# Three reorderings in an eight-core transformer block: two residuals sooner, a finer wait for the cumulated sums, earlier weight loads

### What is the reference?

```python
h    = rmsnorm(x, norm_mix_pre);  proj = h @ w_in
g    = log_sigmoid(g_lr @ gla_gate_w2 + b) / 16        # cumulated over the tokens
o    = concat[GLA(q, k, v, g) * silu(r), DSA(q, k, v, top-256 keys by indexer score)]
x    = x + rmsnorm(o @ w_out, norm_mix_post)
x    = x + rmsnorm(relu(rmsnorm(x, norm_ffn_pre) @ w_ff1)**2 @ w_ff2, norm_ffn_post)
```

### Which lines change?

- ScalarE writes the high part of XN0 before the gate parts and that of DQ0 where XN0's was; GpSimd writes DQ0's low part directly after XN0's, while VectorE sums the scores, and XN1's where DQ0's was.
- In `cum_sums` the first group of matmuls waits for the gates alone, the second for the first sums of GpSimd, the rest for all of them; before, the first waited for the first sums and the others for all.
- GpSimd rotates the far half of the keys before the weighting of block 1, writes WO0's low part before the own rows (`own_gla`), and takes over WO3's low part from VectorE. The loads of F1_0b and F1_1b stand earlier in the queue, and VectorE does three feed-forward chunks, not two, before the residual.

```diff
-for _n in ("IQ", "KG", "WO3"):
+for _n in ("IQ", "KG"):
     LOW_ON[_n] = "V"
...
             sp.dma_start(w_fpost[:], t_in["w_fpost"].to_broadcast([P, D])).then_inc(q["fpost_in"], 16)
+            load(CHUNKS[FF_FIRST + 1])
             sp.wait_ge(q["gv_ready"], 1)
             load("WO3")
             sp.wait_ge(q["s_ready"], 1)
             load(CHUNKS[FF_FIRST + 2])
-            load(CHUNKS[FF_FIRST + 1])
+            load(CHUNKS[FF_FIRST + 3])
             sp.wait_ge(q["o_t_ready"], 1)
             load(CHUNKS[FF_FIRST + 6])
-            for i in (3, 4, 5, 7):
+            for i in (4, 5, 7):
...
-                    pe.wait_ge(q["later_ready"], min(i, 1) + 1)
+                    if i == 0:
+                        pe.wait_ge(q["g_ready"], 2)
+                    else:
+                        pe.wait_ge(q["later_ready"], min(i, 2))
...
                 dsa_keys(p)
+            act.wait_ge(q["ku_ready"], NB)
+            high("XN0")
             act.wait_ge(q["u_nat"], 2)
...
-            high("XN0")
+            high("DQ0")
...
             gate_ln(1)
-            high("DQ0")
             high("XN1")
...
             low("XN0")
+            low("DQ0")
...
-            low("DQ0")
+            low("XN1")
             weigh(6)
             weigh(5)
-            low("XN1")
             weigh(4)
             low("DQ1")
             weigh(3)
             weigh(2)
             low("XN2")
+            rotate_keys(4)
             weigh(1)
...
             weigh(0)
-            rotate_keys(4)
             rotate_keys(0)
+            low("WO0")
...
-            low("WO0")
             low("WO1")
             low("WO2")
+            low("WO3")
...
             mix_low(1, 6)
-            low("WO3")
...
-            low_upto(FF_FIRST + 1)
+            low_upto(FF_FIRST + 2)
```

### What does the profiler show before the change?

How to read it: one execution, slowest core, us unless ns; L and a number is a source line. 1 busy time by engine, 2 the same in 40 slices (tenths; PEclk the granted TensorE clock), 3 DMA queues, 4 the chain that set the end, 5 groups by cost and what they waited for, 6 DMA issues and landing times.

```text
span 272.0 us, 3669 instructions; the slowest of 8 cores (269.6 to 272.0 us)
## 1 busy us (share of the span) xinstructions
PE 253.1 (93%) x1396; PEld 216.5 (80%) x1396; DVE 215.9 (79%) x294; ACT 179.4 (66%) x240; POOL 82.4 (30%) x71
## 2 busy tenths in 40 slices
PE   0799999999899999999999999999999998999891
PEld 0799999989799999755778788888888886878680
DVE  1369989969999999999594787999986778777833
ACT  3689835979284443177669587969876776877811
POOL 0000012733869789993517950000000000000000
PEclk9999999999999999999999999999999999999997
DMA  6999864122056475998404495979999999999002
GB/s 158 281 335 330 295 239 190 49 75 83 0 138 229 176 248 218 313 313 301 155 0 155 167 311 188 294 296 286 331 336 325 357 336 352 340 351 341 29 1 78
DMA packets 10015, 61.21 MB, mean 225 GB/s; under 512 B 1114, under 2 KB 1548, under 8 KB 3468
## 3 DMA queue, kind: packets, MB, share of 16 engines
q1 hardware_dynamic: 9996, 60.97, 67.5%
HBM read 60.44 MB, written 0.52 MB: 224 GB/s over the span
## 4 chain that ended last, share of the span: by engine, by line
PE 49%; DMA 18%; DVE 18%; ACT 10%; issue 2%; POOL 1%; DVEq 0%; SPq 0%; ACTq 0%; POOLq 0%
DMA raw<-in_F_6b 11%; PE ps L397 9%; PE ps L399 9%; PE ps L398 8%; DVE ring_lo L1291 6%; DMA raw<-in_F_3b 5%; PE ps L419 5%; PE ps L442 4%; PE ps L444 4%; ACT ring_hi L831 3%; PE ps L451 3%; DMA raw<-in_XT 2%; PE ps L550 2%; DVE prob L1455 2%; DVE scores L1409 2%
## 5 line engine op out<-in xcount | busy, mean ns | idle before, releaser
L831 ACT CAST ring_hi<-raw 128x2048 fp32r<-128x2048 f32 x29 | 55.1, 1910 | 15.1 <-DMA raw<-in_XN 3.4
L1291 DVE TENSOR_TENSOR ring_lo<-raw,ring_hi 128x2048 fp32r<-128x2048 f32 x21 | 47.7, 2288 | 9.5 <-ACT ring_hi L831 9.5
L1423 DVE TENSOR_SCALAR_CACHE_REDUCE junk<-scores,key 128x1024 bf16<-128x1024 f32 x32 | 40.9, 1279 | 1.1
L1163 POOL TENSOR_TENSOR ring_lo<-raw,ring_hi 128x2048 fp32r<-128x2048 f32 x8 | 36.8, 4615 | 1.2 <-DVE ik_d L1381 1.2
L1291 DVE TENSOR_TENSOR more_lo<-raw,more_hi 128x2048 fp32r<-128x2048 f32 x12 | 27.2, 2287 | 4.4 <-ACT more_hi L831 4.4
L442 PE MATMUL ps<-ring_hi,xt_hi 128*128 128x340 f32 x64 | 21.5, 340 | 8.7 <-ACT xt_hi L839 8.7
L831 ACT CAST more_hi<-raw 128x2048 fp32r<-128x2048 f32 x12 | 22.6, 1910 | 3.8 <-DMA raw<-in_F_5b 2.1
L397 PE MATMUL ps<-ring_hi,xt_hi 128*128 128x256 f32 (+1 forms) x80 | 23.9, 299 | 0.0
L399 PE MATMUL ps<-ring_hi,xt_lo 128*128 128x256 f32 (+1 forms) x80 | 23.5, 293 | 0.0
L398 PE MATMUL ps<-ring_lo,xt_hi 128*128 128x256 f32 (+1 forms) x80 | 23.5, 293 | 0.0
L444 PE MATMUL ps<-ring_lo,xt_hi 128*128 128x340 f32 x64 | 21.2, 336 | 0.0
(11 more groups left out here) (284 smaller groups left out, 661.0 us busy)
## 6 DMA issues: line engine op xcount, KB each, us to landing
raw<-in_XN SPq DMA_DIRECT2D x3, 1024.0 KB, 6.1
raw<-in_WO SPq DMA_DIRECT2D x3, 1024.0 KB, 7.1
raw<-in_XT SPq DMA_DIRECT2D x2, 1024.0 KB, 15.0
raw<-in_DQ SPq DMA_DIRECT2D x2, 1024.0 KB, 6.1
w_gr<-in_GR SPq DMA_DIRECT2D x2, 1024.0 KB, 8.4
w_gv<-in_GV SPq DMA_DIRECT2D x2, 1024.0 KB, 9.2
raw<-in_F_0a SPq DMA_DIRECT2D x2, 1024.0 KB, 11.8
raw<-in_F_0b SPq DMA_DIRECT2D x2, 1024.0 KB, 6.4
```

The source lines that it names most:

```text
L831: act.copy(split_of(n)[0], raw_of(n)).then_inc(q["w_hi"], 1)
L1163: pool.tensor_tensor(lo, raw_of(n), hi.bitcast(F32), ALU.subtract).then_inc(q["low_g"], 1)
L1291: dve.tensor_tensor(lo, raw_of(n), hi.bitcast(F32), ALU.subtract).then_inc(q["low_v"], 1)
L1423: link(dve.tensor_scalar(junk[:], scores[:], thr, None, ALU.is_ge, ALU.add, accum_out=count[:]))
```

### How fast was the old version?

| what | value |
|---|---|
| time, median of 3 runs | 274.57 us (273.17 to 275.63) |
| the profiled execution | 273.77 us, its span 272.0 us (cores 269.6 to 272.0) |
| granted TensorE clock, each core | 0.994 to 0.999 |
| busy share of the span | PE 93%, VectorE 79%, ScalarE 66%, GpSimd 30% |
| moved by DMA | 61.21 MB, mean 225 GB/s |

### Did it help?

New time over old: 1.0119, so slower.

| | before | after |
|---|---|---|
| time, median of 6 runs | 274.54 us | 278.1 us |
| ratio to before, 95% interval | 1 | 1.0119 (1.0081 to 1.0158) |
| profiled execution | 273.77 us, span 272.0 us | 278.08 us, span 276.4 us |
| spans of the 8 cores | 269.6 to 272.0 us | 272.8 to 276.4 us |
| granted TensorE clock, each core | 0.994 to 0.999 | 0.982 to 0.993 |

A forecast was written before the change was run, and what follows sets the result against it. TensorE was taken as the bound, so only its waits could be saved: 2.0 + 0.2 - 1.0, about 1.2 us, and a little for steadier DMA, giving 272.9 us, between 270.8 and 275.2 us.

The forecast's parts named there:

- the hold: Indexer's scores: GpSimd's DQ0 low part, about 57.1 to 61.7 us, holds VectorE up; about 1.3 us stays in the chain.
- its twin: Second such product of the scores, at 59.88 us before; forecast to end near 62.0, not 60.4 us.
- ScalarE's reordering: Ahead of the scores: ScalarE's new order of high parts adds some 0.3 us to the chain.
- the search and the softmax: Gates and search start 1.6 us later; despite VectorE's 3.1 us slack, about 1 us reaches the softmax and TensorE.
- The finer wait of the cumulated sums: TensorE's cumulated sums: removes most of 0.72 us of waits, but the score delay mostly loses that 0.7 us again.
- The feed-forward gain: Feed-forward layer: F1_0b loaded near 122 us, not 150.86, so TensorE's 2.0 us of waits for low hidden rows should go.

### Why was the prediction wrong: the hold was foreseen, but for the wrong product and at a third of its length?

The forecast was 272.9 us, a little faster, between 270.8 and 275.2 us; measured were 278.1 us, 1.2% slower. Point by point:

- **The main cause.** GpSimd's low part of the weight chunk DQ0, moved to run directly behind that of XN0 while VectorE sums the indexer's scores, holds VectorE's first product of the scores up until GpSimd is done. The product takes 4.58 us in place of 0.75. From it to TensorE's cumulated sums the time grows from 10.99 to 15.31 us. With the low parts of DQ0 and XN1 put back, the rest of the change kept, the kernel took 273.63 us, 0.9984 of before; with only the early low parts in the kernel before, 278.5 us, 1.0149.
- **The step that failed is which product is held, and with it the length of the hold.** The prediction saw the conflict in the trace: the first product was 0.75 us long with GpSimd busy, its twin 0.48 us with GpSimd idle. It then took the first product as ending between the two passes, and only the twin as held, for 1.3 us. In the kernel before, the first product was ready 0.47 us before XN0's pass ended (56.64 against 57.11 us), so it had that pass alone to wait for. In the changed kernel it was ready only at 58.13 us, 0.28 us after DQ0's pass had begun (57.85 us; 0.23 to 0.28 us on all cores), and waited for nearly all of it: 62.71 - 58.13 us. The sums behind it, and the gates at their end, come 3.9 us later (7.75 to 11.61).
- **A delay of 0.6 us decided it.** ScalarE's reordering, forecast at 0.3 us, cost 0.6 us ahead of the first product (6.11 to 6.73 us), in every kernel that had it. The lead of 0.47 us was in the rows before the change, and the forecast delay left 0.17 us of it, a margin that the prediction did not weigh; 0.6 us used it up. With the lead kept, the product might have gone in between the two passes: on all eight cores of the changed kernel another such VectorE operation, the comparison for the ties, became ready while GpSimd was in an operation with more queued behind it, ran at the end of that one, and GpSimd's next took about 1.2 us in place of 0.73. The lines of VectorE and GpSimd on the slowest core are below. So this is argued from rows; no run gave the first product its lead back with DQ0 in the early place.

```profile
127.46 2.62 DVE L1441 TENSOR_SCALAR ties<-scores,key 128x1024 f32<-128x1024 f32 x1
...
125.00 4.53 POOL L1168 TENSOR_TENSOR ring_lo<-raw,ring_hi 128x2048 fp32r<-128x2048 f32 x1
129.49 1.17 POOL L1257 TENSOR_TENSOR own_gla<-own_gla,q_n 128x256 f32<-128x256 f32 x1
```

- **The path to TensorE was missed.** The prediction followed the delay through the search and the softmax, with 3.1 us of slack on VectorE. It reached TensorE much sooner: the ReLU buffers are two, so ScalarE waited 3.9 us for the product, and TensorE 2.6 us for ScalarE. Around the end of that idle stretch TensorE's granted clock fell to 0.50 on seven of the eight cores, for some 3.4 us on six and 6.8 us on the slowest, where matmuls of 0.40 us took 0.63. With useless matmuls in the gap the clock stayed at 1.00 and TensorE came from the first product to the cumulated sums in 14.01 us instead of 15.31: 1.3 us for the clock, 3.0 us for the hold. In the kernel's time this 1.3 us did not show clearly (1.0111 of before with the gap filled, against 1.0119).
- **The finer wait of the cumulated sums, forecast to be mostly lost, was worth 0.7 us or a little more.** With the product freed by reading the ReLU from PSUM, the stage behind the first cumulated sum took 66.02 us on the mean in place of 66.73, and 65.74 on four cores. In the changed kernel it took 66.20.
- **A new wait, put at nothing in the forecast.** With the low parts of DQ0 and XN1 put back, TensorE waited 0.7 to 1.2 us for the weighted keys of block 0, which GpSimd now weights behind the rotation of the far half of the keys; in the changed kernel the wait was 0.4 to 0.9 us on four cores, before the change none. That it comes from the rotation is read off GpSimd's order; no run puts the rotation back alone.
- **The feed-forward gain was right in kind and too large.** F1_0b was loaded at 129.6 instead of 150.9 us and the waits for the low part of the hidden rows fell from 2.0 to 0.2 us. But 2.0 us was that of one core, the one with the longest such stage (94.5 us); on the other seven that wait was 0.2 to 0.9 us. The mean of the 8 cores fell from 93.12 to 92.24 us, 0.9 us, and to 92.77 us with the early low parts alone, so not all of it can be put down to the loads.
- **The mechanism itself was put to a test, not argued.** With GpSimd's order of the change untouched and VectorE reading the ReLU from PSUM, the product took 0.75 us under GpSimd's pass and the kernel 273.8 us, 0.9975 (0.9955 to 0.9995) of before. That is what was left of the gain: 0.7 us behind the cumulated sums and 0.8 us in the feed-forward layer, less 0.7 us lost ahead of the sums.

### What carries over to other kernels?

Before a long GpSimd pass is moved into a stretch where GpSimd is idle, look at what VectorE does there: the product here (a plain `tensor_scalar` from SBUF to SBUF), ready while GpSimd was in such a pass, waited for its end, however short it was itself, so one 4.6 us pass over a chain of operations of 0.5 to 0.8 us is a stop, not a background job. Lay both engines on one time axis and ask how small a shift changes who comes first; here 0.6 us turned a wait of 0.5 us into one of over 4 us. If the place is wanted nonetheless, let VectorE's source lie in PSUM. And follow a delay through the smallest buffer on its way (here two ReLU buffers), and reckon that an idle TensorE can cost again behind the idle stretch, by its clock.

### What did the runs show of the hardware?

- A VectorE `tensor_scalar` from SBUF to SBUF that waited for a GpSimd operation went in ahead of GpSimd's next one where that was a `tensor_tensor`: after the change the comparison for the ties did so on all eight cores (on the slowest ready at 127.46 us, in a pass that ended at 129.53, done at 130.08 us). Ahead of memsets it did not: in the kernel before, on five cores, the same comparison took 2.45 to 2.50 us instead of the 0.78 to 0.92 on the other three, where it went in between two `tensor_tensor`. On core 2 it was ready at 121.73 us, GpSimd went from its own rows (to 122.30 us) straight into three memsets (to 123.69 us), and the comparison ended half a microsecond behind the last of them.
- Not every operation from SBUF to SBUF was held: the 32 search steps, which also write out a sum, took 1.28 us each, with GpSimd in a low part or idle.
- Reading from PSUM cost the sums of two tensors nothing: three took 2.46 us from either place. The product with a scalar took 0.75 us from PSUM, with GpSimd busy, and 0.48 us from SBUF with GpSimd idle; from PSUM with GpSimd idle it was not timed.
- The same idle stretch of 2.6 us does not bring every core's clock down: in the changed kernel it fell on seven cores, where the stretch from the first product to the cumulated sums took 15.14 to 16.30 us, and stayed up on one, where it took 13.97 us. With the gap filled the eight cores took 13.99 to 14.05 us.
